# All five projections of a tile first on TensorE, then the convolution, in a conditioned decoder layer

## The edit

In tiles 0 to 6 TensorE now takes u, za, zb (with two of the next tile's transposes before its last group), the convolution, the other two transposes, two output groups, the statistics, and six output groups. In the last tile the order is u, convolution, za, statistics, zb, six output groups of tile 6, pointwise and group linear, the other two output groups of tile 6, and then those of tile 7. The banks are handed out by the same rule in the new order. ScalarE and VectorE follow, and GpSimd issues the load of w_out in tile 0 after the normalized convolution has been copied back. The numbers and kinds of the instructions that compute stay as they were.

```diff
@@ pe(e), one tile
                 for j in range(4):
                     in_proj("u", k, j, j)
-                for i in range(4):
-                    conv(k, i)
-                if k == NT - 1:
-                    out_proj(b, 0)
-                    out_proj(b, 1)
-                for j in range(4):
-                    in_proj("za", k, j, 4 + j)
-                if k == NT - 1:
-                    out_proj(b, 2)
-                    out_proj(b, 3)
-                stats(k)
-                for j in range(4):
-                    if k == 0 and j == 3:
-                        transposes(1, 0)
-                        transposes(1, 1)
-                    in_proj("zb", k, j, 16 + j)
-                if k == 0:
-                    transposes(1, 2)
-                    transposes(1, 3)
-                elif k < NT - 1:
-                    transposes(k + 1, 0)
-                    transposes(k + 1, 1)
-                    out_proj(b, 0)
-                    out_proj(b, 1)
+                if k < NT - 1:
+                    for j in range(4):
+                        in_proj("za", k, j, 4 + j)
+                    for j in range(4):
+                        if j == 3:
+                            transposes(k + 1, 0)
+                            transposes(k + 1, 1)
+                        in_proj("zb", k, j, 16 + j)
+                    for i in range(4):
+                        conv(k, i)
                     transposes(k + 1, 2)
                     transposes(k + 1, 3)
-                    for i in range(2, 8):
-                        out_proj(b, i)
+                    if k > 0:
+                        out_proj(b, 0)
+                        out_proj(b, 1)
+                    stats(k)
+                    if k > 0:
+                        for i in range(2, 8):
+                            out_proj(b, i)
                 else:
-                    for i in range(4, 8):
+                    for i in range(4):
+                        conv(k, i)
+                    for j in range(4):
+                        in_proj("za", k, j, 4 + j)
+                    stats(k)
+                    for j in range(4):
+                        in_proj("zb", k, j, 16 + j)
+                    for i in range(6):
                         out_proj(b, i)
                     pointwise(k)
                     for g in range(4):
                         group_linear(k, g)
+                    out_proj(b, 6)
+                    out_proj(b, 7)
                     for i in range(8):
                         out_proj(k, i)
@@ act(e), one tile
-                for i in range(4):
-                    square(k, i)
-                za_out(k, 0)
-                za_out(k, 1)
                 if more:
+                    za_out(k, 0)
+                    za_out(k, 1)
                     norm_x(nx + 3)
-                za_out(k, 2)
-                za_out(k, 3)
-                zb_out(k, 0)
-                std_c(k)
-                for j in range(1, 4):
-                    zb_out(k, j)
-                if more:
+                    za_out(k, 2)
+                    za_out(k, 3)
+                    for j in range(4):
+                        zb_out(k, j)
                     for c in range(4):
                         h_out(k + 1, c)
+                    for i in range(4):
+                        square(k, i)
+                    for c in range(4, 8):
+                        h_out(k + 1, c)
+                    std_c(k)
                     if b >= 0:
                         final(4 * b)
-                    for c in range(4, 8):
-                        h_out(k + 1, c)
                     for j in range(4):
                         lnv_out(k, j)
@@ dve(e), one tile
                 pooled_out(k, 0)
-                conv_out(k, 0)
-                conv_out(k, 1)
-                if k == 1:
-                    fold(2)
                 pooled_out(k, 1)
-                conv_out(k, 2)
-                conv_out(k, 3)
...
                 pooled_out(k, 2)
...
+                if not more:
+                    for i in range(4):
+                        conv_out(k, i)
+                pooled_out(k, 3)
+                if more:
+                    for i in range(4):
+                        conv_out(k, i)
+                    if k > 0:
+                        residual(b, 0)
+                        residual(b, 1)
                 conv_norm(k)
-                pooled_out(k, 3)
                 if k == 0:
                     continue
                 if more:
-                    for i in range(8):
+                    for i in range(2, 8):
                         residual(b, i)
                 else:
-                    for i in range(4, 8):
+                    for i in range(6):
                         residual(b, i)
                     for mo in range(4):
                         yb_out(k, mo)
                     for g in range(4):
                         ya_out(k, g)
+                    residual(b, 6)
+                    residual(b, 7)
@@ pool(e)
-            e.wait_ge(S["mod"], 1)
-            for kc in range(8):
-                e.dma_start(out=wout[:, kc, :],
-                            in_=w_out[kc * 128:(kc + 1) * 128, :]).then_inc(S["d_wout"], 16)
...
+                if k == 0:
+                    e.wait_ge(S["mod"], 1)
+                    e.wait_ge(S["d_cn"], 128)
+                    for kc in range(8):
+                        e.dma_start(out=wout[:, kc, :],
+                                    in_=w_out[kc * 128:(kc + 1) * 128, :]).then_inc(S["d_wout"], 16)
```

More of the change, by code:

```diff
@@ L78, in pf_groups @@
             order += [("pw", b, j) for j in range(4)] + [("gl", b, j) for j in range(4)]
-        order += [(kind, k, j) for kind in ("u", "cv") for j in range(4)]
-        if k == NT - 1:
-            order += [("op", b, 0), ("op", b, 1)]
-        order += [("za", k, j) for j in range(4)]
-        if k == NT - 1:
[L84 to L90, removed]
+        if k < NT - 1:
+            order += [(kind, k, j) for kind in ("u", "za", "zb", "cv") for j in range(4)]
+            if k > 0:
+                order += [("op", b, 0), ("op", b, 1)]
+            order += [("st", k, 0)]
+            if k > 0:
+                order += [("op", b, i) for i in range(2, 8)]
+        else:
+            order += [(kind, k, j) for kind in ("u", "cv", "za") for j in range(4)]
+            order += [("st", k, 0)]
+            order += [("zb", k, j) for j in range(4)]
+            order += [("op", b, i) for i in range(6)]
             order += [("pw", k, j) for j in range(4)] + [("gl", k, j) for j in range(4)]
+            order += [("op", b, 6), ("op", b, 7)]
             order += [("op", k, i) for i in range(8)]
@@ L215, in build_nc @@
         pT = [ps("pT%d" % i, [128, 1024], BF16) for i in range(2)]
-        NB = 6
-        pF = [ps("pF%d" % i, [128, 512], F32) for i in range(NB)]
+        pF = [ps("pF%d" % i, [128, 512], F32) for i in range(6)]
         groups = pf_groups()
-        place = {g: n for n, g in enumerate(groups)}
+        place = {g: n % 6 for n, g in enumerate(groups)}
+        last_in = {}
+        before = {}
+        for g in groups:
+            before[g] = last_in.get(place[g])
+            last_in[place[g]] = g
         def bank(kind, k, i):
-            return pF[place[kind, k, i] % NB]
+            return pF[place[kind, k, i]]
         def col(c, n=1):
@@ L369, in take @@
             def take(kind, k, i):
-                n = place[kind, k, i]
-                if n >= NB:
-                    sem, count = freed_by(groups[n - NB])
+                if before[kind, k, i] is not None:
+                    sem, count = freed_by(before[kind, k, i])
                     e.wait_ge(S[sem], count)
-                return pF[n % NB]
+                return bank(kind, k, i)
             def transposes(k, q):
@@ L523, in pe @@
                     in_proj("u", k, j, j)
-                for i in range(4):
-                    conv(k, i)
-                if k == NT - 1:
-                    out_proj(b, 0)
-                    out_proj(b, 1)
-                for j in range(4):
-                    in_proj("za", k, j, 4 + j)
-                if k == NT - 1:
-                    out_proj(b, 2)
-                    out_proj(b, 3)
-                stats(k)
-                for j in range(4):
-                    if k == 0 and j == 3:
-                        transposes(1, 0)
-                        transposes(1, 1)
-                    in_proj("zb", k, j, 16 + j)
-                if k == 0:
-                    transposes(1, 2)
-                    transposes(1, 3)
-                elif k < NT - 1:
-                    transposes(k + 1, 0)
-                    transposes(k + 1, 1)
-                    out_proj(b, 0)
-                    out_proj(b, 1)
+                if k < NT - 1:
+                    for j in range(4):
[7 more added lines that the diff above has]
+                        conv(k, i)
                     transposes(k + 1, 2)
```

(51 more changed lines are left out.)

## What the kernel has to compute

```python
mod = silu(c) @ w_ada + b_ada
shift, scale, gate = split(mod, 3)
h = LN(x) * (1 + scale) + shift
u_a, z_a, glu_b, z_b = split(h @ w_in + b_in)          # 512, 512, 1024, 512 columns
pooled = trailing means of u_a over 2, 4, 8, 16 tokens, minus u_a     # 4 groups of 128
y_a = (einsum(pooled, w_pool) + b_pool) * ls_pool * silu(z_a)
v = glu_b[:512] * sigmoid(glu_b[512:])
v = silu(LN(depthwise_conv31(v) + b_dw) * ln_conv_g + ln_conv_b)
y_b = (v @ w_pw + b_pw) * silu(z_b)
y = concat(y_a, y_b) @ w_out + b_out
out = LN_post(alpha * x + gate * y) * g + b
```

## The kernel as it stood

| what | value |
|---|---|
| three runs | 611.48, 612.08, 624.18 us, median 612.08 |
| the profiled execution, its own time | 608.43 us |
| its span in the profile | 606.5 us on the slowest core, 600.8 to 606.5 over the eight |
| TensorE (PE) busy | 523.7 us, 86% |
| VectorE (DVE) busy | 372.9 us, 61% |
| GpSimd (POOL) busy | 334.6 us, 55% |
| ScalarE (ACT) busy | 293.3 us, 48% |
| chain that ended last | PE 76%, DMA 10%, issue 4%, DVE 4% |

### One profiled run, no edit

How to read it: one execution, slowest core, us unless ns; L and a number is a source line. 1 busy time by engine, 2 the same in 40 slices (tenths; PEclk the granted TensorE clock), 3 DMA queues, 4 the chain that set the end, 5 groups by cost and what they waited for, 6 DMA issues and landing times.

```text
span 606.5 us, 12705 instructions; the slowest of 8 cores (600.8 to 606.5 us)
## 1 busy us (share of the span) xinstructions
PE 523.7 (86%) x4257; PEld 278.7 (46%) x4313; DVE 372.9 (61%) x560; ACT 293.3 (48%) x389; POOL 334.6 (55%) x360
## 2 busy tenths in 40 slices
PE   0048859689999999998999999999999999999691
PEld 0044445336544565445544654465446554555240
DVE  3985625249985657573576567656656564646767
ACT  3333416453567366625564395447643765134330
POOL 6230225105748672886168564868485749543784
PEclk9999969799999999998999999999999999999987
DMA  8999999808131582139211842175215321460423
GB/s 168 195 163 190 188 233 185 152 21 244 53 105 70 118 269 36 71 89 262 62 45 49 238 139 33 70 200 185 36 71 170 113 35 71 127 223 9 111 92 138
DMA packets 42833, 76.21 MB, mean 126 GB/s; under 512 B 4593, under 2 KB 26737, under 8 KB 42642
## 3 DMA queue, kind: packets, MB, share of 16 engines
q1 hardware_dynamic: 32450, 58.17, 32.5%
q0 software_dynamic: 10320, 17.24, 17.6%
HBM read 64.57 MB, written 16.78 MB: 134 GB/s over the span
## 4 chain that ended last, share of the span: by engine, by line
PE 76%; DMA 10%; issue 4%; DVE 4%; SPq 2%; ACT 2%; POOL 1%; DVEq 0%; ACTq 0%; POOLq 0%
PE pF L403 40%; PE pF L471 17%; PE pF L425 7%; DMA win<-w_in 6%; PE pF L448 5%; DMA arena<-arena 2%; PE pF L472 2%; PE pT L390 2%; DMA v<-vsrc 2%; SPq L323 1%; PE pF L437 1%; PE pF L434 1%; PE pF L457 1%; SPq L317 1%; DVE arena L849 1%
## 5 line engine op out<-in xcount | busy, mean ns | idle before, releaser
L403 PE MATMUL pF<-hT,win 128*128 128x512 bf16 x1247 | 282.0, 384 | 13.5 <-DMA win<-w_in 6.8
L403 PEld LDWEIGHTS pF<-hT,win 128*128 128x128 bf16 x1280 | 124.9, 99 | 162.0 <-issue 19.4
L471 PE MATMUL pF<-wout,arena 128*128 128x512 bf16 x433 | 103.6, 379 | 0.8
L1113 POOL TENSOR_TENSOR scr<-ubuf 128x527 f32<-128x527 f32 x32 | 38.2, 1193 | 68.8 <-ACT ubuf L599 32.3
L778 DVE SCALAR_TENSOR_TENSOR vsrc<-pF,colt,arena 128x512 bf16<-128x512 f32 x32 | 36.4, 1145 | 61.8 <-PE pF L403 45.4
L1141 POOL TENSOR_TENSOR fball<-fball,gpbt 128x1024 f32<-128x1024 f32 x28 | 65.9, 2353 | 9.0 <-ACT fball L634 9.0
L1143 POOL TENSOR_TENSOR fball<-fball,gpbt 128x1024 f32<-128x1024 f32 x28 | 65.9, 2355 | 4.0
L471 PEld LDWEIGHTS pF<-wout,arena 128*128 128x128 bf16 x448 | 43.3, 98 | 49.8
L570 ACT ACTIVATE xn<-xin,lstat 128x1024 bf16<-128x1024 f32 x30 | 37.1, 1242 | 54.5 <-POOL lstat L1092 52.9
L859 DVE SCALAR_TENSOR_TENSOR fball<-fball,pF 128x512 f32<-128x512 f32 x56 | 38.5, 687 | 32.9 <-PE pF L472 31.4
L634 ACT ACTIVATE fball<-fball,fstat 128x1024 f32<-128x1024 f32 x28 | 34.6, 1238 | 39.0 <-POOL fstat L1102 39.0
(11 more groups left out here) (136 smaller groups left out, 705.9 us busy)
## 6 DMA issues: line engine op xcount, KB each, us to landing
xin<-x SPq DMA_DIRECT2D x30, 512.0 KB, 8.2
fball<-x SPq DMA_DIRECT2D x30, 512.0 KB, 9.0
y<-fball SPq DMA_DIRECT2D x28, 512.0 KB, 2.8
win<-w_in POOLq DMA_DIRECT2D x5, 1024.0 KB, 49.7
v<-vsrc SPq DMA_DIRECT2D x64, 68.0 KB, 2.6
arena<-arena SPq DMA_DIRECT2D x64, 64.0 KB, 2.4
wout<-w_ada POOLq DMA_DIRECT2D x4, 512.0 KB, 17.8
arena<-w_ada POOLq DMA_DIRECT2D x4, 512.0 KB, 27.9
```

The lines of the kernel that those rows point to most:

```text
L403: ins = e.matmul(bk[:], lhsT=win[:, kc, m * 128:(m + 1) * 128], rhs=hT[:, kc, :], start=(kc == 0), stop=(kc == 7))
L471: e.matmul(bk[:], lhsT=lhs, rhs=wout[:, kc, h * 512:(h + 1) * 512], start=(kc == 0), stop=False)
L1113: ins = e.tensor_tensor(out=a[:, 1:W], in0=src[:, 1:W], in1=src[:, 0:W - 1], op=ALU.add)
```

## Timing with the edit

Run time went down by 1.1%.

| | before | after |
|---|---|---|
| runs, us | 611.48, 611.55, 612.08, 624.18 | 604.29, 604.87, 604.98, 606.05 |
| median | 611.82 | 604.92 |
| ratio, 95% interval | | 0.9891 (0.9872 to 0.9911) |
| profiled execution, its own time | 608.43 | 604.29 |
| its span, slowest core and all cores | 606.5 (600.8 to 606.5) | 602.4 (598.9 to 602.4) |

The run of 624.18 us is an execution in a slower state, 2% above the three others, and is left out of the ratio. Without it the median before is 611.55 us, so the change took 6.6 us (1.1%) off.

A forecast was written before the change was run, and what follows sets the result against it. The prediction took TensorE to bound the kernel from the second tile to the seventh. It summed 612 - 6 (first tile) - 3 (last tile) + 6 (steady tiles) = 609 us, range 600 to 622.

The forecast's parts named there:

- Last tile, forecast 3 us: Last tile: earlier statistics and two output groups kept back fill about half of the 3.05 and 2.95 us waits, 3 us.
- First tile, forecast 6 us: First tile: z projections fill TensorE's 8.74 us wait for v; with statistics about 3 us later, 6 us are won.
- The later load of w_out: First tile: wout's load no longer runs beside the chain's copies, which should give back more than the statistics' 3 us delay.
- the overlap: First tile: z projections run during the 8.74 us wait for v; part of the 6 us gain expected there.
- Steady tiles, forecast +6 us: Steady tiles: statistics some 12 us later delay the u evictions; 1 us of new wait in each of six tiles.
- the queue named: Steady tiles: later statistics, residuals behind normalization on VectorE, GpSimd's affine about 6 us later, u1 to u3 evicted behind it.
- nothing could be won in the steady part: Second to seventh tile: TensorE busy 61.63 of 62.00 us; groups move within a tile, none removed, so no gain.
- The strongest way to the other side: Steady tiles: loop longer than the 62.8 us tile by 3.5 us in six tiles, about 624 us; slower by over 2%: 0.15.

## Review

### Why the prediction missed: the last tile gave 5.3 us instead of 3, the first tile nothing instead of 6

**The outcome and its main cause.** I forecast 609 us, 3 below before; it became 604.9, 6.6 below. The direction and the range held, the size did not, and that the range held is in part luck: the 6 us that the first tile did not give were made up by the last tile, by cheaper steady tiles and by pauses that went from the slowest core. What made the kernel faster is the new order of the last tile. With that alone on the kernel before it took 606.0 us against 611.3, and with everything else but that it took 612.2. The last tile used to leave TensorE idle twice. It waited 3.05 to 3.35 us for lnv, the normalized convolution, because the statistics stood behind four output groups. And it waited 2.95 us for the gated outputs, because no group was left to fill the time. Putting the statistics ahead of the output groups removed the first wait (2.8 us of the median core's span: 608.2 us with the changed tiles 0 to 6 and the old last tile, 605.4 with the statistics ahead as well). Keeping two output groups for behind the pointwise and group-linear products removed the second (another 3.3 us, to 602.15).

**Last tile, forecast 3 us: the step that was mis-sized.** I said that about half of the 6.0 us of waits would be filled. All but 0.26 us were. And a term was missing, the clock. In the kernel before the matmuls behind the second wait ran slowly on seven of the eight cores, and on two of them those behind the first wait as well. On core 4 eight took 2.82 us and the next seven 2.48, until the time of eight fell back to 1.89, so about 1.7 us were lost. These are its timeline and a window in the slow stretch, with a granted clock of 0.50 (the third figure from the end):

```profile
579.42 2.48 PE L471 MATMUL pF<-wout,xn 128*128 128x512 bf16 x7
...
583.89 1.89 PE L471 MATMUL pF<-wout,xn 128*128 128x512 bf16 x8
```

```profile
577.50:580.50 3.00, 3.00 (x8) 1.06 (x7) 0.69 (x1) 0.12 (x1) 2.86 (x2) 0.50 0.02 5
```

Matmuls start 0.43 us apart in the slow stretch and 0.22 in the fast one, a factor of two, which are the levels of 1.2 and 2.4 GHz. The Trainium skill, "TensorE: Matmul & The Clock Gate", in "What's actually happening", names these two levels of the clock, and the rows agree. From the seventh pointwise group to its last instruction TensorE gained 7.4 us in the profiled executions (75.7 to 68.3 us by the medians of the two pieces; 68.6 with the last tile alone). Of that the work of VectorE behind TensorE's end gave 2.0 back (12.8 to 14.8 us). The piece was 13.6 us when all eight output groups stood ahead of the pointwise group, so 1.2 of the 2.0 goes with the two residuals of tile 6 that now stand behind the gated outputs. What is left is 5.4 us there, and 5.3 in the time of the kernel with the last tile alone.

**First tile, forecast 6 us: the step that failed.** I expected most of the filled wait for v, the convolution's input, to be kept. The 8.7 us wait was filled, and TensorE reached the second tile 7.6 us earlier (106.46 instead of 114.07 on core 4). All of that was then given back at the wait for sig, which grew from 1.75 to 7.75 us, and in slow matmuls behind it. I saw that wait and its chain (statistics, normalization, copies back, lnv, sig), but took the start of the chain to be only 3 us later. In the medians of the eight cores:

| chain in the first tile, us | before | after | after, with w_out loaded as early as before |
|---|---|---|---|
| statistics read by VectorE | 98.8 | 104.9 | 106.1 |
| first copy back issued | 106.0 | 111.2 | 112.4 |
| from there to ScalarE's start on lnv (after: on its table load) | 15.2 | 6.9 | 9.6 |
| lnv done, sig can start | 124.1 | 122.3 | 126.0 |
| first pointwise group | 133.2 | 134.1 | 137.2 |

The statistics came 6 us later, not 3: on every core TensorE paused inside them, at the same instruction, for 1.3 to 4.8 us ("issue": nothing that the profile shows releases it). A table load of 1.28 us now lies on the chain too, because the square root stands directly ahead of lnv. These rows are ScalarE's timeline after:

```profile
108.70 0.35 ACT L627 ACTIVATE ve<-ve,epst 128x64 f32<-128x64 f32 x1
119.71 1.28 ACT L631 ACT_TABLE_LOAD   x1 [10.66 <-DMA arena<-arena]
121.01 2.92 ACT L631 ACTIVATE arena<-arena,colt 128x512 bf16<-128x512 bf16 x4
```

The later load of w_out helped, as forecast: with it back in its old place the changed kernel took 609.5 instead of 604.9 us. That left 1.8 us at lnv. The clock took more than that. After 7.6 to 9.4 us of idle time TensorE on core 4 ran thirteen matmuls in 4.38 us, where the kernel before ran fifteen in 3.61 after its 1.75 us wait. From the end of the wait for sig to the first pointwise group it took 6.9 us on every core before and 8.2 to 9.8 after. The same window of core 4, before and after, has a granted clock of 1.00 and of 0.50:

```profile
126.00:130.00 4.00, 2.67 (x12) 1.30 (x14) 2.69 (x3) 3.99 (x7) 0.00 (x0) 1.00 0.00 0
126.00:130.00 4.00, 3.64 (x9) 1.38 (x11) 2.21 (x3) 3.98 (x5) 1.10 (x4) 0.50 1.06 149
```

So the first pointwise group came 0.9 us later than before. The step that failed is the overlap: the filled wait was taken as time won, while sig, at the end of its chain, could start only 1.8 us earlier.

**Steady tiles, forecast +6 us: the wait was right, the gain beside it was missed.** I forecast 1 us of new wait in each of six tiles. It came in five, as a wait of TensorE for the PSUM bank of a u group: 0.4 to 1.7 us each, 5.2 to 6.1 us per core. It came through the queue named: later statistics, later residuals, later affine work on GpSimd, later read-out of u. The five tiles took 4.4 us more by the medians, and not more, because one of them had been 2.2 us longer than the others before (65.0 against 62.8). I had said from a window of 200 to 262 us that nothing could be won in the steady part; that pause lies behind the window. When ScalarE read out u ahead of the norm that waits for GpSimd, these waits were gone and the time fell to 602.3 us, with 4.1 us off the median core. So the order on ScalarE made the wait, and the loop through GpSimd was not too long for a tile. The strongest way to the other side, a loop that costs 3.5 us per tile, did not come.

**What I had not counted: the slowest core.** The metric is the slowest of eight cores. Before, it stood 4.4 us above the median core (605.0 and 609.4 us of span, medians of 25 runs). With the change it was 0.9 us above (602.15 and 603.05, 4 runs). So the median core gained 2.9 us and the slowest 6.4. In the kernel before all cores pause in the convolution of the fourth tile (k = 3) at its 148th matmul, for 1.1 to 2.7 us. On three of the four cores with pauses above 2 us the clock falls and the projection behind runs slowly as well, 8.4 to 8.8 us instead of 6.9 to 7.1. On core 4:

```profile
272.58 4.55 PE L425 MATMUL pF<-v,wconv 128*128 128x64 bf16 x148
279.80 0.52 PE L425 MATMUL pF<-v,wconv 128*128 128x64 bf16 x12 [2.67 <-issue]
280.50 8.41 PE L403 MATMUL pF<-hT,win 128*128 128x512 bf16 x31 [0.18 <-issue]
```

Tiles 0 to 6 of the change do away with that pause. They cost the median core 3.2 us (605.0 to 608.2, where they alone were changed) and the slowest only 0.9. With the last tile alone the slowest core stood 5.4 us above the median one, so the median core there was faster than with the whole change (598.75 against 602.15) while the time was not. The slowest core of that profiled execution had such pauses twice, 2.05 us in the fourth tile and 2.60 us in the convolution of the last, and took 47.7 us from the seventh pointwise group to the eighth, where every core of the changed kernel took 43.9 to 44.1. No run varied these pauses by themselves, so their share is read from the traces and is not shown by an experiment. By the slowest core's span the two halves measured apart add to -4.4 (-5.3 and +0.9), the whole to -6.4. The 2 us between are not settled; the pauses that the last tile alone left on its slowest cores would fit.

### What to carry to other kernels

Where TensorE is busy without a break in the steady part, look for time in the first and last iteration, and count each wait there with the slow matmuls behind it: here 6.0 us of waits were worth 7.4 us of TensorE's time. Keep independent groups for the places where nothing else is left to issue, at the end of the last iteration. A wait that is filled at one place only counts once the next chain is followed: here 7.6 us won ahead of sig were all lost again, in the wait for sig and at the lower clock behind it.

When groups that need a read-out are moved next to each other, look at what stands between the read-outs on the reading engine: one norm that waited for a third engine cost 4 us on the median core. For a metric that is the slowest core, compare the slowest and the median core separately.

### What the runs showed of the hardware

TensorE stopped at fixed instructions with nothing to wait for that the profile shows. The place is the same on all cores and another in each of the two orders: behind matmul 148 of 160 of a convolution before, behind number 19 of 32 in the second half of the first tile's statistics after, for up to 2.7 and 4.8 us. Near both pauses an instruction packet of 16 KB moves on every core. In the kernel before the data queue is full at that time, in the kernel after it often is not. These are the queues of core 4 (packets, MB, share of 16 engines), before from 277 to 280 us and after from 98 to 106 us:

```profile
q1 hardware_dynamic: 252, 0.91, 105.2%
q8 instruction: 1, 0.02, 2.3%
q14 instruction: 1, 0.01, 1.3%
```

```profile
q0 software_dynamic: 249, 0.48, 36.8%
q1 hardware_dynamic: 140, 0.49, 20.5%
q8 instruction: 1, 0.02, 0.8%
```

That may be a block of instructions that comes late. Full data queues do not explain it alone, and it was not tested. The Trainium skill, "Runtime: NRT & Kernel Launch", section "Instruction fetch mechanics", says that each sequencer fetches its program in 16 KiB blocks of 256 instructions over its own queue, and that crossing a block is mostly hidden. The size agrees with the profile's page of this kernel, which has 36 packets and 0.59 MB on queue 8, some 16 KB each. If the pauses are late blocks, one cost up to 4.8 us, while on each core of both kernels at most three such pauses behind the start were longer than 0.6 us.

The copies back of the normalized convolution (eight of 64 KB) took 15.2 us in the kernel before, beside the load of w_out, 6.9 without it, and 9.6 with the load put back beside them, from first issue to use.

The length of one wait did not settle whether the clock fell. In the kernel before the wait of 2.95 us was followed by half the clock on seven of the eight cores. The wait of 3.05 to 3.35 us just ahead of it was followed by half the clock on two cores and by full speed on six (on core 4 sixteen matmuls in 3.61 us). Waits of 1.75 and 2.36 us for sig were followed by full speed.
